# Retention norms of three units per layer taken as 512-wide sums over the partitions

## The diff under test

For the first three retention units of a layer (4, 5 and 6) the column sums, the 128x4 root and reciprocal and the broadcast are replaced. ScalarE writes the squares twice, in fp32 and rounded to fp32r; GpSimd takes the difference as the low part; TensorE multiplies both parts by a 128x128 matrix of minus ones, which gives minus the sum over the partitions in all 128 rows; ScalarE takes the root 512 wide with scale -1/128; VectorE takes the reciprocal 512 wide in place and multiplies. The sums of units 4 and 5 are made two units later (in units 6 and 7), behind the AQ chunk; the sum of unit 6 is made between the second and third part of the output projection. Unit 7 keeps the old way.

```diff
--- before.py
+++ after.py
@@ -309,7 +309,6 @@
 
     for l in (2, 3):
         base = 8 * (l - 2)
-        norm = None
         for u in range(8):
             a = u - 1
             T = begin()
@@ -330,10 +329,9 @@
                     steps.append(dict(op="att_scores2", l=l, u=a, g=base + a))
                 if sub == 1 and 2 <= u < SP_PAIRS:
                     steps.append(dict(op="att_scores3", l=l, u=a, g=base + a))
-                if sub == 0 and norm:
-                    steps.append(dict(op="stat_bcast", **norm))
-                    steps.append(dict(op="ret_norm", l=l, u=a - 1, s=norm["stat"]))
-                    norm = None
+                if sub == 0 and a > SP_PAIRS:
+                    steps.append(dict(op="ret_sum", l=l, u=a - 1))
+                    steps.append(dict(op="ret_norm", l=l, u=a - 1))
             after_tile(T)
             T = begin(late_ada=u == SP_PAIRS, late_low=u == SP_PAIRS) if u > 0 else second
             chunk("AV", T, l=l, u=u, g=base + u, sub=0, tmp=False, post=False)
@@ -351,7 +349,7 @@
             if u == 7:
                 steps.append(dict(op="mix_split", l=l, high=range(2, 6), low=range(4, 6)))
             if a >= SP_PAIRS:
-                norm = stat(P, 1, False, "ret2", 7, (7,))
+                steps.append(dict(op="ret_squares", l=l, u=a))
 
         C = st["C"] + (l == 2)
 
@@ -360,9 +358,10 @@
 
         steps.append(dict(op="att_scores", l=l, u=7, g=base + 7))
         T = begin(late_ada=True, late_low=True)
-        out_part(0, 1, 2, 3)
-        steps.append(dict(op="stat_bcast", **norm))
-        steps.append(dict(op="ret_norm", l=l, u=6, s=norm["stat"]))
+        out_part(0, 1)
+        steps.append(dict(op="ret_sum", l=l, u=6))
+        out_part(2, 3)
+        steps.append(dict(op="ret_norm", l=l, u=6))
         steps.append(dict(op="late_low", T=T, ada=False))
         steps.append(dict(op="mix_split", l=l, high=(6,), low=(6,)))
         steps.append(dict(op="att_mid", l=l, u=7, g=base + 7))
@@ -551,6 +550,9 @@
         rot_t = place("rot_t", [P, S], F32, b + 58 * KB)
         rot_y = place("rot_y", [P, S], F32, b + 60 * KB)
         ret_sq = place("ret_sq", [P, S], F32, s_at)
+        ret_sq_lo = place("ret_sq_lo", [P, S], F32R, s_at)
+        ret_sq_hi = place("ret_sq_hi", [P, S], F32R, s_at + 2 * KB)
+        ret_sd = place("ret_sd", [P, S], F32, s_at + 4 * KB)
         o_other = place("o_other", [P, S], F32, s_at + 2 * KB)
         o_sum = place("o_sum", [P, S], F32, s_at + 4 * KB)
         outf = place("outf", [P, DC, S], F32, h_at)
@@ -691,6 +693,9 @@
         rs_lo_done = sem("rs_lo_done")
         ro_full = sem("ro_full")
         rsq_done = sem("rsq_done")
+        rsq_lo_done = sem("rsq_lo_done")
+        rsum_full = sem("rsum_full")
+        rsd_done = sem("rsd_done")
         m_hi_done = sem("m_hi_done")
         m_lo_done = sem("m_lo_done")
         in_order = {e: sem(f"{e}_in_order") for e in ("act", "dve", "pool")}
@@ -815,7 +820,8 @@
         RET_UNIT = [8 * (r // RH) + SP_PAIRS + r % RH for r in range(2 * RH)]
         HEAD_CHUNK = tile_done[head_tile - 1][1]
         stats = [d for d in steps if d["op"] == "stat_cols"]
-        RET_INDEX = {d["stat"]: i for i, d in enumerate(d for d in stats if d["lhs"] == "ret2")}
+        RET_INDEX = {d["stat"]: RH * (i + 1) - 1 for i, d in enumerate(d for d in stats if d["lhs"] == "ret2")}
+        SUMMED = {(l, SP_PAIRS + i): (RH - 1) * (l - 2) + i + 1 for l in (2, 3) for i in range(RH - 1)}
         RET_STAT = {i: s for s, i in RET_INDEX.items()}
         LEFT_STAT = {(d["border"], d["lhs"]): d["stat"] for d in stats if d["half"] == 0}
         H_BASE = {0: 0, 1: DC, 2: DC + ITEMS, 3: DC + 2 * ITEMS}
@@ -1423,6 +1429,14 @@
                         for b in range(NB):
                             ins = pe.matmul(bank[:, 7, b:b + 1], src[:, blocks[b]], column, start=True, stop=True)
                     ins.then_inc(stc_done, 1)
+                elif op == "ret_sum":
+                    g = 8 * (d["l"] - 2) + d["u"]
+                    pe.wait_ge(rsq_lo_done, SUMMED[d["l"], d["u"]])
+                    pe.wait_ge(mixf_done, g)
+                    minus_ones = rmats[:, 1, :]
+                    pe.matmul(bank[:, 7, :], minus_ones, ret_sq_lo[:], start=True, stop=False, skip_group_check=True)
+                    pe.matmul(bank[:, 7, :], minus_ones, ret_sq_hi[:], start=False, stop=True,
+                              skip_group_check=True).then_inc(rsum_full, 1)
                 elif op == "stat_bcast":
 
                     pe.wait_ge(str_done, d["stat"] + 1)
@@ -1867,9 +1881,19 @@
                     else:
                         r = RH * (l - 2) + u - SP_PAIRS
                         act.wait_ge(ro_full, r + 1)
-                        if r >= 1:
+                        if u > SP_PAIRS:
+                            act.wait_ge(rsum_full, SUMMED[l, u - 1])
+                        elif l > 2:
                             act.wait_ge(stc_done, cols_full(RET_STAT[r - 1]))
-                        act.activation(ret_sq[:], bank[:, 5 + r % 2, :], ACT.Square).then_inc(rsq_done, 1)
+                        ins = act.activation(ret_sq[:], bank[:, 5 + r % 2, :], ACT.Square)
+                        if u < 7:
+                            ins = act.activation(ret_sq_hi[:], bank[:, 5 + r % 2, :], ACT.Square)
+                        ins.then_inc(rsq_done, 1)
+                elif op == "ret_sum":
+                    act.wait_ge(rsum_full, SUMMED[d["l"], d["u"]])
+                    act.wait_ge(mixf_done, 8 * (d["l"] - 2) + d["u"])
+                    act.activation(ret_sd[:], bank[:, 7, :], ACT.Sqrt, scale=-1.0 / P,
+                                   bias=col("eps", 1)).then_inc(rsd_done, 1)
 
 
         @block.vector
@@ -2534,11 +2558,19 @@
                 elif op == "ret_norm":
                     k = d["u"] - SP_PAIRS
                     g = 8 * (d["l"] - 2) + d["u"]
-                    dve.wait_ge(stb_done, d["s"] + 1)
+                    dve.wait_ge(ro_full, RH * (d["l"] - 2) + k + 1)
+                    if d["u"] == 7:
+                        dve.wait_ge(stb_done, d["s"] + 1)
                     dve.wait_ge(chunk_taken, taken(AG_CHUNK[g] + 1))
                     dve.wait_ge(mixf_done, g)
                     link(dve.tensor_tensor(mixf[:, k, :], bank[:, 5 + k % 2, :], ag[:, g % 2, :], ALU.mult))
-                    dve.tensor_tensor(mixf[:, k, :], mixf[:, k, :], bank[:, 7, :], ALU.mult).then_inc(mixf_done, 1)
+                    if d["u"] == 7:
+                        factor = bank[:, 7, :]
+                    else:
+                        dve.wait_ge(rsd_done, SUMMED[d["l"], d["u"]])
+                        link(dve.reciprocal(ret_sd[:], ret_sd[:]))
+                        factor = ret_sd[:]
+                    dve.tensor_tensor(mixf[:, k, :], mixf[:, k, :], factor, ALU.mult).then_inc(mixf_done, 1)
                 elif op == "mix_split":
                     l = d["l"]
                     for i in d["low"]:
@@ -2623,6 +2655,9 @@
                     pool.wait_ge(chunk_taken, taken(AG_CHUNK[d["g"]] + 1))
                     pool.tensor_tensor(mixf[:, RH + d["u"], :], o_sum[:], ag[:, d["g"] % 2, :],
                                        ALU.mult).then_inc(mixf_done, 1)
+                elif op == "ret_squares":
+                    pool.wait_ge(rsq_done, RH * (d["l"] - 2) + d["u"] - SP_PAIRS + 1)
+                    pool.tensor_tensor(ret_sq_lo[:], ret_sq[:], f(ret_sq_hi[:]), ALU.subtract).then_inc(rsq_lo_done, 1)
                 elif op == "mixb_split":
                     pool.wait_ge(chunk_full, XB_LAST + 1)
                     for n in () if "T" in d else d["part"]:
```

## The program it belongs to

```python
def retention(q, k, v):
    ...
    o = (o_inner + o_cross).reshape(b, h, s, v.shape[-1])
    mu = jnp.mean(o, axis=-1, keepdims=True)
    var = jnp.mean(jnp.square(o - mu), axis=-1, keepdims=True)
    return (o - mu) * lax.rsqrt(var + EPS)

def hybrid_layer(x, c_act, norm_g, w_ada, b_ada, w_in, w_out, pos):
    ...
    y_ret = merge_heads(y_ret) * jax.nn.silu(rg)
    ...
    y = jnp.concatenate([y_ret, y_sb], axis=-1) @ w_out
    return x + gate[:, None, :] * y
```

## Baseline

| what | value |
|---|---|
| median of the runs | 1319.28 us |
| lowest run | 1318.82 us |
| span of the profiled execution | 1317.2 us |
| PE busy | 1289.7 us (98%) |
| PEld busy | 1106.0 us (84%) |
| DVE busy | 941.3 us (71%) |
| ACT busy | 580.2 us (44%) |
| POOL busy | 357.4 us (27%) |
| chain that ended last | PE 88%, DVE 5%, issue 3%, ACT 1% |

### Its profile

How to read it: one execution, slowest core, us unless ns; L and a number is a source line. 1 busy time by engine, 2 the same in 40 slices (tenths; PEclk the granted TensorE clock), 3 DMA queues, 4 the chain that set the end, 5 groups by cost and what they waited for, 6 DMA issues and landing times.

```text
span 1317.2 us, 18039 instructions
## 1 busy us (share of the span) xinstructions
PE 1289.7 (98%) x6874; PEld 1106.0 (84%) x6874; DVE 941.3 (71%) x1415; ACT 580.2 (44%) x889; POOL 357.4 (27%) x262
## 2 busy tenths in 40 slices
PE   5999999999999999999999999999999999999997
PEld 5998888778898888888888878888888988888887
DVE  7765654796777558888678888776785577776663
ACT  1422322321264347666422587653452477734441
POOL 1200210055620004655434221122115322221122
PEclk9999999999999999999999999999999999999999
DMA  9565666537725620111234311213533111212111
GB/s 376 171 199 180 187 201 193 158 117 204 234 79 153 174 87 21 41 52 51 88 122 142 112 65 64 96 53 110 154 97 115 65 64 65 95 55 75 64 64 64
DMA packets 35093, 155.18 MB, mean 118 GB/s; under 512 B 6848, under 2 KB 9024, under 8 KB 23744
## 3 DMA queue, kind: packets, MB, share of 16 engines
q1 hardware_dynamic: 35008, 154.04, 36.9%
HBM read 151.92 MB, written 2.10 MB: 117 GB/s over the span
## 4 chain that ended last, share of the span: by engine, by line
PE 88%; DVE 5%; issue 3%; ACT 1%; POOL 1%; DMA 1%; SPq 0%; DVEq 0%; POOLq 0%; ACTq 0%
PE bank L971 25%; PE bank L973 24%; PE bank L972 24%; PE bank L1334 2%; PE bank L1319 1%; PE bank L1338 1%; PE bank L1179 1%; DVE keep L2477 1%; PE bank L1510 1%; PE bank L1537 1%; PE bank L1535 1%; DMA ada_first<-adat 1%; PE bank L1307 1%; PE bank L1306 1%; PE bank L978 1%
## 5 line engine op out<-in xcount | busy, mean ns | idle before, releaser
L971 PE MATMUL bank<-h_lo,w_hi 128*128 128x512 f32 (+1 forms) x1064 | 407.1, 383 | 0.7 <-DVE k_both L2045 0.5
L973 PE MATMUL bank<-h_hi,w_hi 128*128 128x512 f32 (+1 forms) x1064 | 402.5, 378 | 0.0
L972 PE MATMUL bank<-h_hi,w_lo 128*128 128x512 f32 (+1 forms) x1064 | 402.2, 378 | 0.0
L1883 DVE TENSOR_TENSOR w_lo<-w_raw,w_hi 128x2048 fp32r<-128x2048 f32 (+2 forms) x91 | 207.1, 2275 | 75.6 <-ACT w_hi L1557 75.4
L971 PEld LDWEIGHTS bank<-h_lo,w_hi 128*128 128x128 f32 x1064 | 200.2, 188 | 37.6 <-issue 1.8
L973 PEld LDWEIGHTS bank<-h_hi,w_hi 128*128 128x128 f32 x1064 | 200.1, 188 | 37.7
L972 PEld LDWEIGHTS bank<-h_hi,w_lo 128*128 128x128 f32 x1064 | 200.3, 188 | 36.3 <-issue 0.2
L1557 ACT ACTIVATE w_hi<-w_raw 128x2048 fp32r<-128x2048 f32 (+2 forms) x91 | 166.7, 1832 | 89.7 <-PE bank L973 72.9
L1925 DVE SCALAR_TENSOR_TENSOR acc<-ada_raw,cond_four,acc 128x1024 f32<-128x1024 f32 x62 | 87.5, 1411 | 3.9 <-DMA ada_raw<-adat 1.0
L1685 ACT ACTIVATE tmp<-bank 128x512 f32<-128x512 f32 x48 | 28.8, 600 | 112.3 <-PE bank L973 111.1
L2477 DVE TENSOR_TENSOR_SCAN keep<-keep,rmats 128x127 f32<-128x127 f32 (+2 forms) x64 | 57.8, 942 | 1.0
(11 more groups left out here) (359 smaller groups left out, 2688.1 us busy)
## 6 DMA issues: line engine op xcount, KB each, us to landing
w_raw<-wt SPq DMA_DIRECT2D x83, 1024.0 KB, 5.5
ada_raw<-adat SPq DMA_DIRECT2D x256, 128.0 KB, 2.9
ada_first<-adat SPq DMA_DIRECT2D x16, 512.0 KB, 12.2
ada_raw<-adat SPq DMA_DIRECT2D x32, 256.0 KB, 5.7
w_raw<-wt SPq DMA_DIRECT2D x8, 640.0 KB, 3.9
spare_raw<-wt SPq DMA_DIRECT2D x3, 1024.0 KB, 5.1
x<-xt SPq DMA_DIRECT2D x4, 512.0 KB, 15.5
out<-outf SPq DMA_DIRECT2D x16, 128.0 KB, 1.8
```

The source lines that it names most:

```text
L971: pe.matmul(dst, ah, bl, start=start, stop=False, skip_group_check=True)
L972: pe.matmul(dst, al, bh, start=False, stop=False, skip_group_check=True)
L973: return pe.matmul(dst, ah, bh, start=False, stop=stop, skip_group_check=True)
L1883: dve.tensor_tensor(w_lo[wb[T]][:, 0:n], w_raw[wb[T]][:, 0:n], f(w_hi[wb[T]][:, 0:n]), ALU.subtract).then_inc(w_lo_done, 1)
```

## On the chip

Change in run time: +1.2%.

The changed kernel took 1336.22 us (median; 1333.98 to 1336.58) beside 1319.05 us (the table before has 1319.28 us, from three of the four runs): 1.012 times the time of before, interval 1.0105 to 1.0135; the medians differ by 17.2 us. One of the four runs of before took 1855.0 us, a slow run that the ratio leaves out. The forecast was 1325 us, at most 1329.

The account below looks back on a forecast made before the run. TensorE was taken to bound the retention stage, issuing back to back. Per layer 1.9 us gained and 5.0 us lost make 3.1 us net, two layers 6 us: 1325 us, 0.4% slower, range 1316 to 1329 us.

Parts of the forecast that it names:

- the sum: Forecast's total per layer: 1.9 us gained by two middle units, 5.0 us lost at the third; 3.1 us net loss.
- the reciprocals of the two units in the middle of a layer are hidden: VectorE, units 4 and 5: rotation work starts earlier and about 3 us are spare before the next low weights, hiding the reciprocals.
- TensorE issues back to back, and each unit saves it 0.95 us: Retention stage: column sums 0.81 us and broadcast 0.60 us give way to two products at 0.46 us; six units 5.7 us.
- A wide reciprocal costs 4 us: VectorE, each changed unit: the 512-wide reciprocal was estimated at 4 us, from about 9 ns a value.
- the way to 1315 us: Strongest way to the other side: reciprocal at ordinary pace, 0.7 us; layer ends slip under 2 us or nothing, TensorE's saving stays.
- The delay at unit 6 moves the last unit's broadcast by 5.0 us: Layer end: unit 6's reciprocal and multiply end near 989.9, not 984.3; with 0.6 us slack, unit 7's broadcast comes 5.0 us later.
- The root is late behind the weight split and the table load: ScalarE, unit 6: root of 0.6 us follows a 1.90 us split and 1.28 us table load, ready near 985.2.

## Review

### Why the prediction was wrong

The main cause is the norm of unit 6, the retention head that is finished just before the last one of a layer. With the new norm for that unit alone the kernel took 1335.61 us, against 1336.22 us with all three and 1319.25 us with none. Its root is late and its reciprocal takes 3.35 us on VectorE; the last unit's norm waits for both, with TensorE behind it, and TensorE then comes back at the lower clock. The forecast was 1325 us, at most 1329, and 1336.22 us were measured: 17.2 us slower than before, where the sum had 6.2 us. Of the 11 us between them 6.4 us lie at unit 6, where the sum had 10.0 us and 16.4 were measured, and 4.6 us at the two middle units, where the sum had 3.8 us less and 0.8 us more were measured.

- **What failed first: the sum had no term for the clock.** In the changed kernel the granted clock was 1.00 up to the wait of 3.91 us for the last unit's squares, and 0.53 of full speed in the 6.6 us behind it. Products then started 0.43 us apart, not 0.23. That is 2.15 us in each layer between the last unit's column sums and its broadcast (4.43 us where it took 2.28), and more on the products behind it. It happened in layer 3 after 4.73 us of waiting too, and in layer 2 after a wait of 3.67 us in the middle. The Trainium skill, "TensorE: Matmul & The Clock Gate", section "Wait — 56ns, not 53.3ns?", gives 426.7 ns between 512-column products at 1.2 GHz; the 0.43 us of the trace agrees. No run here held the clock up through the same waits, so the clock's share is read from rows and not isolated.
- **What failed second: the reciprocals of the two units in the middle of a layer are hidden.** With only those two in the new way the kernel took 1320.04 us, 0.8 us more than before, where the sum had 3.8 us less. In layer 3 they were hidden: it gained 1.8 us. In layer 2 it lost 2.5 us. The sum had about 3 us to spare before the next tile's low weights are needed; behind the first middle unit the kernel before had 2.3 us in layer 2 (ready at 944.5, needed at 946.8) and 4.0 us in layer 3 (1223.9, 1227.9). VectorE's rotation work did start earlier, but only by 1.3 us behind the first reciprocal's unit (929.36 after 930.69) and 0.5 us behind the second's (957.66 after 958.18). A reciprocal of 3.35 us then pushed layer 2's low weights 2.05 us later while TensorE asked for them 1.5 us earlier, since it had saved that time itself: a wait of 1.4 us. The second reciprocal pushed the low parts for the output projection (a wait of 1.5 us with the two units alone, 3.7 us in the full change). The sum had looked at one consumer of VectorE's queue and had not taken TensorE's own gain off the slack. In layer 3 of the full change the weights came 0.1 us before they were needed, so it held there only just.
- **TensorE issues back to back, and each unit saves it 0.95 us: right, with its parts mis-sized.** In layer 3 of the changed kernel no new wait falls before the scores of the last unit. The products just ahead of the first unit's column sums came 11.0 us later than before (1209.32 after 1198.31), those scores 8.3 us later (1264.13 after 1255.80): 2.7 us saved by then, and 3 x 0.81 + 2 x 0.14 = 2.7 was the sum's figure for that part. But the sum took the length of the broadcast, 0.60 us, for its cost. Over the same neighbours the stretch with the broadcast took 0.90 us before (926.16 to 927.06) and the one with the two new products 0.92 us (925.26 to 926.18): that exchange saves nothing. The column sums cost 0.89 us instead of 0.81 (1.70 us from the products ahead of them to the scores before, 0.81 now), and that is the whole saving.
- **A wide reciprocal costs 4 us: right in kind, too high.** It took 3.35 us, six times. The working did not give 4 us either: 9 ns a value for 512 values is 4.6 us, and 6.5 ns a value were measured. Without it, and with all else as in the change, the kernel took 1322.46 us; 13.8 us of the loss hang on it. This also settles the way to 1315 us, which the forecast saw if the reciprocal were as quick as a multiply: even with none at all the kernel was 3.2 us slower than before.
- **The delay at unit 6 moves the last unit's broadcast by 5.0 us: nearly right at full clock, in part by luck, and mis-sized in truth.** With only unit 6 changed, the column sums of the last unit started 5.3 us later than before (991.70 after 986.43) and the broadcast 7.4 us later (996.13 after 988.71). The root ended 1.1 us later than the sum had it (986.26 against 985.2), because the weight split ahead of it did not start 0.6 us earlier than before but 0.4 us later: VectorE's low part, beside GpSimd's subtraction, took 1.77 us instead of 0.68 and held it up. The reciprocal was 0.65 us shorter than estimated, and the two errors cancelled in the main.
- **Left out: GpSimd's subtraction.** It takes 1.29 us, and a VectorE subtraction beside it took 1.67 us where it takes 0.69 us alone. Without GpSimd's part the kernel took 1333.09 us, 3.1 us less. The Trainium skill, "GPSIMD Engine Reference", section "Specifications", says that GpSimd's SBUF interfaces are shared with VectorE and that there is contention with VectorE's instructions that have two SBUF inputs; VectorE's subtraction has two, and the trace agrees.
- **The root is late behind the weight split and the table load: right.** With the root put ahead of the split the kernel took 1331.20 us, 5.0 us less, for 1.8 us less delay at two places. That the gain is larger than the delay fits the clock: the work between the last unit's column sums and its broadcast took 4.00 and 3.32 us there, not 4.43 us twice.
- **The list of waits named ScalarE's squares, and they were a small part of the cause.** With the squares of the last unit moved ahead of the other unit's split, TensorE waited at the same instruction for VectorE's last multiply instead, 5.4 us in two waits where it was 8.6 us, and the kernel took 1333.58 us, 2.6 us less.

The budget closes for unit 6 alone, read from the rows of the kernel with that unit changed. The column sums of the last unit came 5.3 us later in layer 2 and another 5.4 us in layer 3, where the sum had 5.0 for each with that unit's own saving already in it. The slow stretch up to the broadcast adds 2 x 2.15 us, and the slow products behind the broadcast 0.4 and 1.0 us. Together that is 16.4 us, and 16.4 us were measured (1335.61 - 1319.25). How the loss of the two middle units divides between reciprocal and GpSimd is open: in the full change the wait of 1.4 us falls to 0.4 us without GpSimd's subtraction and goes without the reciprocal, so of that wait the reciprocal alone makes 0.4 us and the two together 1.4 us; the others were not separated.

### What to carry to other kernels

An operation that takes work off a full TensorE pays only if nothing it adds elsewhere stands in front of TensorE in program order: follow the engine's queue to every later consumer, and take the time saved off the slack as well. Price a wait of several microseconds with what comes behind it, since here 3.9 us of waiting were followed by some 6 us of products at half clock. Work that repeats in several layers can have more slack in one than in the other: here the same reciprocals were hidden in layer 3 and not in layer 2. Narrow statistics (128x4) cost little on VectorE and ScalarE; widening them to 512 moved 3.35 us per unit onto a queue whose slack was smaller.

### What the runs showed of the hardware

- VectorE's reciprocal on 128x512 fp32 took 3.35 us each time, a multiply of that size 0.69 us: 6.5 ns a value against 1.35 ns.
- After waits of 3.67, 3.91 and 4.73 us TensorE's 512-column products started 0.43 us apart instead of 0.23. Without the reciprocal, where the waits were 1.40 and 1.35 us, the granted clock fell as well: 0.89 and 0.76 of full speed in the 5 us windows from 985 and from 990 us.
- A VectorE subtraction of two SBUF tiles took 1.67 to 1.78 us beside a GpSimd subtraction, and 0.69 us without one.
- A ScalarE table load took 1.28 us, and the root behind it started 0.02 us after its end (986.97 and 988.27).
